# Two sums of weight blocks: accumulating DMAs replaced by one VectorE addition per job

### Which function is being tuned?

```python
D_MODEL, D_FF = 1024, 2816

def _swiglu(x, wg, wu, wd):
    return (jax.nn.silu(x @ wg) * (x @ wu)) @ wd

def _layer(x, ...):
    x = x + 0.5 * _swiglu(_rmsnorm(x, w['ffn1_norm_g']), w['ffn1_w_gate'], w['ffn1_w_up'], w['ffn1_w_down'])
    ...
    x = x + 0.5 * _swiglu(_rmsnorm(x, w['ffn2_norm_g']), w['ffn2_w_gate'], w['ffn2_w_up'], w['ffn2_w_down'])
    return x, ...
```

### Which lines change?

SyncE's loads of blocks 2 and 0 now count on the same semaphore as the loads of slots 3 and 4, the two accumulating DMAs per job are gone, and one VectorE instruction of two times 512 (or 384) elements adds slots 0 and 2 to slots 3 and 4. It stands in VectorE's program at the product P5 of the job before; for the first Strassen job of each FFN it stands four products ahead of the end of the plain jobs.

```diff
--- before.py
+++ after.py
@@ -556,11 +556,11 @@
                     sp.wait_ge(sem("prod_lo"), below(J - 2, W22))
                 else:
                     sp.wait_ge(sem("prod_lo"), max(below(J - 2, P4), below(J - 2, P5)))
-                sp.dma_start(block(2), src[1][:, nk:2 * nk, :]).then_inc(sem(f"main_in{J % 2}"), 16)
+                sp.dma_start(block(2), src[1][:, nk:2 * nk, :]).then_inc(sem(f"left_in{J % 2}"), 16)
                 if not plain(J - 2):
                     sp.wait_ge(sem("prod_lo"), below(J - 2, P6))
                     sp.wait_ge(sem("slot_sums"), SUM_NO[J - 2, P3])
-                sp.dma_start(block(0), src[0][:, 0:nk, :]).then_inc(sem(f"main_in{J % 2}"), 16)
+                sp.dma_start(block(0), src[0][:, 0:nk, :]).then_inc(sem(f"left_in{J % 2}"), 16)
                 if not plain(J - 2):
                     sp.wait_ge(sem("prod_lo"), below(J - 2, P3))
                 sp.dma_start(block(1), src[0][:, nk:2 * nk, :]).then_inc(sem(f"job_in{J % 2}"), 16)
@@ -642,24 +642,6 @@
                            allow_slow_non_contiguous=True).then_inc(sem("small_in"), 16)
 
 
-            def add_on_load(J):
-
-                kind, n, c, t = JOBS[J]
-                k0, nq = CHUNKS[c]
-                b_, nk = 5 * (J % 2), half_size(J) // 128
-                if kind == "down":
-                    cols = [down[n][:, k0:k0 + 2 * nq, 128 * (2 * t + m):128 * (2 * t + m) + 128] for m in range(2)]
-                else:
-                    cols = [(gate if kind == "gate" else up)[n][:, :, 128 * (k0 + t + nq * m):128 * (k0 + t + nq * m) + 128]
-                            for m in range(2)]
-                pool.wait_ge(sem(f"left_in{J % 2}"), 32 * ((nth(J) + 1) // 2))
-                for q, src in ((4, cols[1][:, nk:2 * nk, :]), (3, cols[0][:, 0:nk, :])):
-                    pool.dma_start(slots[:, b_ + q, 0:128 * nk].rearrange("p (k c) -> p k c", c=128), src,
-                                   accum_op=ALU.add).then_inc(sem(f"sum_in{J % 2}"), 16)
-
-            for J in range(N_PLAIN, N_JOB):
-                add_on_load(J)
-
             pool.wait_ge(sem("evac"), B_IN)
             pool.memset(gla_a[64:128, :, :, 0:64], 0.0).then_inc(sem("zeros_set"), 1)
             pool.wait_ge(sem("zeros_set"), 1)
@@ -757,8 +739,6 @@
             pool.wait_ge(sem("av_mm"), NC)
             pool.wait_ge(sem("v_stored"), 16)
             load_cache(a["cache_mem_v"], 7, V_BUF[7])
-            for J in range(N_JOB + N_PLAIN, 2 * N_JOB):
-                add_on_load(J)
 
 
 
@@ -829,13 +809,15 @@
                 last_ = GROUPS[g][-1]
                 for k in GROUPS[g]:
                     J, p_ = SEQ[k]
-                    if p_ in (P1, P4, W11, W21):
-                        act.wait_ge(sem(f"main_in{J % 2}"), 32 * (J // 2 + 1))
+                    if p_ in (W11, W21):
+                        act.wait_ge(sem(f"main_in{J % 2}"), 32 * (J % N_JOB // 2 + 1 + N_PLAIN // 2 * (J // N_JOB)))
+                    elif p_ in (P1, P4):
+                        act.wait_ge(sem(f"left_in{J % 2}"), 64 * ((nth(J) + 1) // 2))
                     elif p_ in (P2, W12, W22):
                         act.wait_ge(sem(f"job_in{J % 2}"), 16 * (J // 2 + 1 + N_PLAIN // 2 * (J // N_JOB)
                                                                  + min(J % N_JOB // 2 + 1, N_PLAIN // 2)))
                     elif p_ in (P5, P7):
-                        act.wait_ge(sem(f"sum_in{J % 2}"), 32 * ((nth(J) + 1) // 2))
+                        act.wait_ge(sem("s13_made"), nth(J))
                     else:
                         act.wait_ge(sem("slot_sums"), SUM_NO[J, p_])
                 if last_ % N_PROD >= 5:
@@ -1329,7 +1311,7 @@
                     b_, hs = 5 * (J % 2), half_size(J)
                     if p_ == P1:
                         dve.wait_ge(sem("prod_lo"), g + 1)
-                        dve.wait_ge(sem(f"sum_in{J % 2}"), 32 * ((nth(J) + 1) // 2))
+                        dve.wait_ge(sem("s13_made"), nth(J))
                         dve.tensor_tensor(slots[:, b_, 0:hs], slots[:, b_, 0:hs], slots[:, b_ + 4, 0:hs], ALU.add)\
                            .then_inc(sem("slot_sums"), 1)
                     if p_ == P2:
@@ -1337,6 +1319,14 @@
                         dve.wait_ge(sem("slot_sums"), SUM_NO[J, P6])
                         dve.tensor_tensor(slots[:, b_ + 1, 0:hs], slots[:, b_ + 1, 0:hs], slots[:, b_, 0:hs], ALU.add)\
                            .then_inc(sem("slot_sums"), 1)
+
+            def add_left(J):
+
+                b_, hs_ = 5 * (J % 2), half_size(J)
+                dve.wait_ge(sem(f"left_in{J % 2}"), 64 * ((nth(J) + 1) // 2))
+                dve.tensor_tensor(slots[:, b_ + 3:b_ + 5, 0:hs_], slots[:, b_ + 3:b_ + 5, 0:hs_],
+                                  slots[:, b_:b_ + 3:2, 0:hs_], ALU.add).then_inc(sem("s13_made"), 1)
+
             rhalf = rinv[:, :].rearrange("p (h t) -> p h t", h=2)
 
             def xs_lo_of(n, j, part):
@@ -1491,6 +1481,10 @@
                 first, end, after = N_PROD * n, N_PROD * (n + 1), N_PROD * n + 4 * N_PLAIN
                 gain = (G_FFN1, G_FFN2)[n]
                 for k in range(first, end + 4):
+                    if k == after - 4:
+                        add_left(N_JOB * n + N_PLAIN)
+                    if after <= k < end and SEQ[k][1] == P5 and SEQ[k][0] + 1 < N_JOB * (n + 1):
+                        add_left(SEQ[k][0] + 1)
                     if k + 4 < end and k > first:
                         g = GROUP_OF[k + 4]
                         if GROUPS[g][-1] == k + 4:
```

### Where does the old version spend its time?

One profiled execution on the slowest core, in us unless ns is written; L12 is line 12 of the kernel. 1 busy time (PEld: TensorE's weight loads), 2 busy tenths in 40 slices (PEclk: granted clock), 3 DMA queues, 4 the chain that ended last, 5 costly groups with the idle time before them and its releaser, 6 DMA issues.

```text
span 1296.0 us, 25334 instructions
## 1 busy us (share of the span) xinstructions
PE 1256.2 (97%) x10321; PEld 1216.5 (94%) x10321; DVE 932.5 (72%) x1326; ACT 617.1 (48%) x962; POOL 196.0 (15%) x184
## 2 busy tenths in 40 slices
PE   7999999999889999999999999999999999999987
PEld 7999999999889999998888899879999999999987
DVE  5988778888793376667766544535698878888885
ACT  6455455555462233345534622324445545645553
POOL 1112222232100000002111000100012222222210
PEclk9999999999899999998999999999999999999988
DMA  6578887888653223324055673541458888798861
GB/s 203 116 158 171 179 171 154 179 189 169 135 118 102 69 80 82 82 82 131 19 132 171 215 244 112 190 176 55 119 124 179 175 177 167 146 199 174 175 125 69
DMA packets 302324, 185.03 MB, mean 143 GB/s; under 512 B 10582, under 2 KB 290368, under 8 KB 302212
## 3 DMA queue, kind: packets, MB, share of 16 engines
q1 hardware_dynamic: 233072, 125.61, 33.8%
q0 software_dynamic: 68976, 57.68, 25.6%
q10 hardware_dynamic: 164, 0.16, 0.0%
HBM read 175.53 MB, written 7.88 MB: 142 GB/s over the span
## 4 chain that ended last, share of the span: by engine, by line
PE 41%; DVE 6%; issue 1%; ACT 1%; DMA 1%; another core or an unknown queue 0%; POOL 0%; SPq 0%; DVEq 0%; ACTq 0%
PE ps L2194 39%; DVE ring_w L1325 2%; PE ps L2697 1%; DMA slots<-in_ffn_w_up 1%; DVE xs_lo L1346 1%; ACT ring_w L845 0%; PE ps L2802 0%; DVE hs L1466 0%; PE ps L2728 0%; DVE hf L1454 0%; DVE hf L1351 0%; DVE xf L1351 0%; DVE hf L1448 0%; DVE xf L1358 0%
## 5 line engine op out<-in xcount | busy, mean ns | idle before, releaser
L2194 PE MATMUL ps<-xs_hi,ring_w 128*128 128x272 f32 x2016 | 382.7, 289 | 3.1 <-DVE ring_w L1325 3.1
L1325 DVE TENSOR_TENSOR ring_w<-slots,ring_w 128x1024 fp32r<-128x1024 f32 (+3 forms) x262 | 273.8, 1046 | 102.3 <-ACT ring_w L845 101.1
L2194 PEld LDWEIGHTS ps<-xs_hi,ring_w 128*128 128x128 f32 x2016 | 316.6, 188 | 3.8 <-DVE ring_w L1325 3.8
L845 ACT ACTIVATE ring_w<-slots 128x1024 fp32r<-128x1024 f32 (+3 forms) x262 | 238.9, 918 | 156.5 <-DVE slots L1333 83.5
L2194 PE MATMUL ps<-xs_lo,ring_w 128*128 128x272 f32 x1008 | 291.7, 289 | 0.0
L2194 PE MATMUL ps<-hs,ring_w 128*128 128x272 f32 x1848 | 242.6, 292 | 10.4 <-DVE hs L1466 7.6
L2194 PEld LDWEIGHTS ps<-hs,ring_w 128*128 128x128 f32 x1848 | 238.3, 192 | 13.0 <-DVE hs L1466 9.0
L2194 PEld LDWEIGHTS ps<-xs_lo,ring_w 128*128 128x128 f32 x1008 | 189.6, 188 | 0.0
L2194 PE MATMUL ps<-xn_hi,w_hi 128*128 128x272 f32 x736 | 155.9, 292 | 1.9 <-DVE w_lo L1290 1.9
L2194 PE MATMUL ps<-xn_hi,w_lo 128*128 128x272 f32 x736 | 153.9, 289 | 0.0
L2194 PE MATMUL ps<-xn_lo,w_hi 128*128 128x272 f32 x736 | 153.4, 288 | 0.0
(11 more groups left out here) (386 smaller groups left out, 1643.1 us busy)
## 6 DMA issues: line engine op xcount, KB each, us to landing
slots<-in_ffn_w_gate SPq DMA_DIRECT2D x106, 256.0 KB, 3.5
slots<-in_ffn_w_up SPq DMA_DIRECT2D x106, 256.0 KB, 3.5
slots<-in_ffn_w_down SPq DMA_DIRECT2D x80, 256.0 KB, 3.4
raw<-in_w_in SPq DMA_DIRECT2D x30, 512.0 KB, 3.8
slots<-in_ffn_w_gate POOLq DMA_DIRECT2D x36, 256.0 KB, 5.6
slots<-in_ffn_w_up POOLq DMA_DIRECT2D x36, 256.0 KB, 5.5
slots<-in_ffn_w_down POOLq DMA_DIRECT2D x32, 256.0 KB, 5.6
slots<-in_ffn_w_down SPq DMA_DIRECT2D x40, 192.0 KB, 2.7
```

The lines of the kernel that those rows point to most:

```text
L845: act.activation(ring_part(g, 0), sources(g), ACT.Copy).then_inc(sem("prod_hi"), 1)
L1325: dve.tensor_tensor(ring_part(g, 1), sources(g), ring_part(g, 0).bitcast(F32), ALU.subtract)\
L2194: return pe.matmul(out, lhsT, rhs, start=start, stop=stop, skip_group_check=onto)
```

### How fast was the old version?

| | before |
|---|---|
| median of runs | 1301.96 us |
| the profiled execution | 1297.84 us (its span: 1296.0 us) |
| TensorE (PE) busy | 1256.2 us, 97% |
| VectorE (DVE) busy | 932.5 us, 72% |
| ScalarE (ACT) busy | 617.1 us, 48% |
| GpSimd (POOL) busy | 196.0 us, 15% |
| moved by DMA | 185.03 MB, 143 GB/s on the mean |
| DMAs issued by GpSimd into `slots` | 104 of 256 KB, and those of the four smaller jobs of each FFN |
| mean granted TensorE clock | 0.986 of full speed |

### What was predicted before the run?

The prediction took TensorE to bound both FFNs, with nearly all additions hidden. Two uncovered places, 0.5 and 0.4 us per FFN, summed to twice 0.9, about 1.8 us, giving 1303.7 us, 8 times in 10 between 1299.8 and 1309.5.

### Did it help?

The kernel now needs 2.1% more time.

The changed kernel takes 1327.58 us (median of four runs, 1324.89 to 1330.47) against 1301.47 us (median of four runs of the kernel before): 26.1 us longer, a ratio of 1.0206 (95% interval 1.019 to 1.0222). Of the four runs two took 1324.89 us and two about 1330.4 us, and the profile is of one of the longer two.

The account below looks back on a forecast made before the run.

Parts of the forecast that it names:

- TensorE bounds the FFNs, and taking the accumulating DMAs away gives back next to nothing: Both FFNs: TensorE is the limit; removing the DMAs saves at most VectorE's slot-sum waits, 0.8 and 1.1 us in the second.
- The addition takes about as long as the split, 1.22 us: Each Strassen job: one added VectorE instruction, two inputs and 1,024 elements a partition, taking 1.22 us like the split.
- VectorE goes from 26.4 to about 30.1 us of 32, still below TensorE, so nearly all of the 60 additions are hidden: Gate and up stretch: three jobs pass in 32 us, VectorE stays below TensorE, and nearly all additions cost nothing.
- The addition stands where VectorE has few other things to do: At the addition's place in VectorE's order: little competing work, with weights split four products ahead, helping hide the additions.
- The blocks have landed long before: Ahead of each addition: the loaded blocks should already be there, helping hide nearly all of the 60 additions.
- 0.5 us per FFN at the first Strassen job: End of the plain jobs, VectorE full: the first addition lengthens TensorE's weight wait by up to 1.2 us, less DMA wait.
- 0.4 us per FFN where the last up job feeds the down jobs: TensorE waits 3.4 us there for split activations; a later VectorE adds about 0.4 us per FFN.
- The last down jobs were put at nothing: End of each FFN: the forecast gave no term; it named only two other places as not covered.
- The way to the other side, 0.1 us on each of 60 jobs, 1309.7 us: Up jobs: VectorE loses its lead and TensorE stalls on every job; slower by over 0.2% had chance 0.36.

### Why was the prediction wrong?

The forecast was 1303.7 us, 1299.8 to 1309.5; the kernel took 1327.58. Its terms add up to 1303.8, which changes nothing. The main cause of the 26.1 us: VectorE executes in order, and in each gate job that follows an up job its order had no gap and the split of the next job's weights came only about 0.5 us before TensorE needed it (an estimate from the timelines). The addition there, 1.22 us, pushes this split back by about 1.0 us, and TensorE waits about 1.0 us, in two places of the job. 18 such jobs lose 17.7 us. With only these 18 additions whole, and the 42 others cut to one column, the kernel took 18.0 us more than before; with all 60 whole but these 18 put four products earlier in VectorE's order, it took 1308.81 us in place of 1327.58. With the accumulating DMAs kept and 60 additions of unused data put at the same places, it took 1323.68 us.

- *TensorE bounds the FFNs, and taking the accumulating DMAs away gives back next to nothing.* Right. With the DMAs gone and the additions cut to one column the kernel took 1298.9 us against 1301.91, a ratio of 0.9967 to 0.9999.
- *The addition takes about as long as the split, 1.22 us.* Right: 1.219 us. The Trainium skill ("VectorE: DVE Perf Modes", on the TRN2 errata) gives (N + 151) / 0.96 ns for an fp32 `tensor_tensor` of N elements, an estimate of 1,224 ns for N = 1,024; the trace agrees.
- *VectorE goes from 26.4 to about 30.1 us of 32, still below TensorE, so nearly all of the 60 additions are hidden.* This is the step that failed. The mean over 32 us spans three jobs of different kinds. An up job's results are finished behind it: product with the gate (1.00 us), sums (0.72 and 0.92), two splits (1.00 and 1.29), so a gate job behind an up job carries most of these 4.9 us besides its own work. There VectorE ran with no gap, while after the change it still stood idle 0.78 and 1.01 us just ahead of that run; this did not help, because the addition stood behind it in VectorE's order. The Trainium skill ("Perfetto Trace Analysis", Identifying the Most-Contended Engine) reads VectorE by its occupancy; here 29.1 of 32 us, 91%, did not show that TensorE was waiting for it, and the wait of single instructions did.
- *The addition stands where VectorE has few other things to do.* Wrong for those jobs: the product P5 of a gate job falls between the up job's product with the gate and its sums, at 307.40 us in a run without a gap that began at 303.38. Right for most of the others: 30 of the other jobs lose nothing, many of them with the addition in the same run without a gap, where the split behind it still had about 1.3 us of margin (estimate from one such job).
- *The blocks have landed long before.* Right: no idle time ahead of any of the 60 additions, and none either where 18 of them stand four products earlier.
- *0.5 us per FFN at the first Strassen job.* Too small in the first FFN: its first Strassen job came 2.0 us later than before; it came 1.3 us later with the 60 unused additions, 3.6 us with 18 others moved, and 0.4 and 0.7 us in the two kernels that cut this addition to one column. Of the 3.5 us of waits that the forecast put at the end of the plain jobs, only 1.5 us were there; 1.9 us was one wait at their start, at 912 us. In the second FFN the cost of this place was not separated from the code ahead of it.
- *0.4 us per FFN where the last up job feeds the down jobs.* The first down job behind it came another 0.3 and 1.0 us later, but between -0.7 and 1.3 us in the four other kernels, so what the addition costs there is not shown.
- *The last down jobs were put at nothing.* The last two of each FFN lost 3.8 us, and 0.2 us with the additions cut to one column. There VectorE also does work for the norm that follows (0.79 and 0.72 us per tile in the first FFN), and TensorE's waits for VectorE to read a result rose from 1.5 to 4.6 us; that the norm's work is what fills VectorE there is read from the timeline and not tested by itself.
- *The way to the other side, 0.1 us on each of 60 jobs, 1309.7 us.* It named the right mechanism, VectorE losing its lead, but spread it evenly, and looked for it in the up jobs: it was 1.0 us on 18 jobs, and the lead was lost in the gate jobs. One split that comes late also holds up the slot sum, ScalarE behind it, and a second product of TensorE (0.57 and 0.38 us).

### What carries over to other kernels?

Before giving an in-order engine new work, look for its gaps in one period of the schedule, instruction by instruction, and for the margin by which its results come ahead of their use; a mean over several unlike jobs hides the one that is full. Here a gap ahead of the deadline made the new work on the engine that feeds the limiting one almost free, and moving it into such a gap was worth much: the same 60 additions cost 26.1 us in one order and 6.9 us in another. Taking traffic from DMA engines that nobody waits for gave back at most 4.3 us of 1,302 here, although they had been over 70% busy.

### What was not expected of the hardware?

Halving the share of the DMA engines (77% to 39% in the gate and up stretch) changed neither of the two splits' durations in the first FFN: VectorE's took 1,223 ns and ScalarE's 1,059 ns (128x1024) with accumulating DMAs into the same slots and without them. TensorE's idle time understates the loss. Over the Strassen jobs behind the first of each FFN the kernel lost 24.1 us; of these 15.1 us show as idle time of TensorE (9.6 before, 24.8 after) and 8.9 us as more busy time for the same 2,354 matmul records in each stretch. In one of the 18 jobs the two weight loads that came late waited 0.57 and 0.38 us, and the matmuls behind them show waits of only 0.35 and 0.19 us.
